# The order of six matmuls in a split product: by half of the tokens instead of by product

**Profiler page.** The page is one execution under the profiler, slowest core; times in us unless marked ns, Lnnn a source line. Parts: engine busy times, 40 slices in busy tenths (PEclk is TensorE's granted clock), DMA queues, the critical chain, the costliest instruction groups (busy, mean ns, idle before and its releaser), DMA issues.

```text
span 2146.6 us, 39281 instructions
## 1 busy us (share of the span) xinstructions
PE 2089.5 (97%) x16369; PEld 2028.2 (94%) x16369; DVE 986.1 (46%) x1295; ACT 639.7 (30%) x903; POOL 139.8 (7%) x146
## 2 busy tenths in 40 slices
PE   8999999999899999999999999999998799999998
PEld 7999999988599999999999999998986799999998
DVE  4575433388655444433444443233455564444332
ACT  5222222222333222222322222223334332222222
POOL 2000002100030000011100000130000110000000
PEclk9999999999999999999999999999999999999999
DMA  5232223354223322233333322333224242232322
GB/s 163 84 93 87 85 85 89 94 136 124 74 69 98 88 85 86 80 91 90 89 88 88 88 85 82 91 84 86 71 58 121 81 123 87 84 87 88 97 83 69
DMA packets 351727, 194.83 MB, mean 91 GB/s; under 512 B 8636, under 2 KB 345758, under 8 KB 351628
## 3 DMA queue, kind: packets, MB, share of 16 engines
q1 hardware_dynamic: 345388, 185.10, 30.1%
q10 hardware_dynamic: 4560, 4.82, 0.7%
q0 software_dynamic: 1696, 3.73, 0.6%
HBM read 177.29 MB, written 8.05 MB: 86 GB/s over the span
## 4 chain that ended last, share of the span: by engine, by line
PE 92%; DVE 3%; ACT 2%; issue 1%; DMA 1%; SPq 1%; POOL 0%; DVEq 0%; ACTq 0%
PE ps L476 83%; PE ps L497 3%; PE ps L1059 1%; PE ps L1321 1%; ACT w_hi L454 1%; PE ps L1068 1%; SPq L878 0%; DMA raw<-in_ffn_w_gate 0%; DVE cv L1629 0%; DVE w_lo L461 0%; PE ps L1175 0%; PE ps L1183 0%; DVE odd_sum L1629 0%; DVE x L1690 0%; DMA raw<-in_conv_w_pw 0%
## 5 line engine op out<-in xcount | busy, mean ns | idle before, releaser
L476 PE MATMUL ps<-xg_hi,w_hi 128*128 128x272 f32 x3344 | 695.8, 289 | 4.3 <-DVE ta L1746 2.2
L476 PE MATMUL ps<-xg_hi,w_lo 128*128 128x272 f32 x3344 | 692.6, 289 | 0.0
L476 PE MATMUL ps<-xg_lo,w_hi 128*128 128x272 f32 x3344 | 689.9, 288 | 0.0
L454 ACT ACTIVATE w_hi<-raw 128x1024 fp32r<-128x1024 f32 x329 | 348.2, 1059 | 1031.0 <-PE ps L476 989.2
L461 DVE TENSOR_TENSOR w_lo<-raw,w_hi 128x1024 fp32r<-128x1024 f32 x329 | 409.1, 1244 | 429.0 <-ACT w_hi L454 428.7
L476 PEld LDWEIGHTS ps<-xg_hi,w_hi 128*128 128x128 f32 x3344 | 526.9, 188 | 8.0 <-issue 3.3
L476 PEld LDWEIGHTS ps<-xg_lo,w_hi 128*128 128x128 f32 x3344 | 525.9, 189 | 0.0
L476 PEld LDWEIGHTS ps<-xg_hi,w_lo 128*128 128x128 f32 x3344 | 522.5, 189 | 0.0
L476 PE MATMUL ps<-h_hi,w_hi 128*128 128x272 f32 x1524 | 316.7, 289 | 6.7 <-DVE x L1896 5.8
L476 PE MATMUL ps<-h_hi,w_lo 128*128 128x272 f32 x1524 | 316.2, 289 | 0.0
L476 PE MATMUL ps<-h_lo,w_hi 128*128 128x272 f32 x1524 | 314.9, 288 | 0.0
(11 more groups left out here) (272 smaller groups left out, 1215.0 us busy)
## 6 DMA issues: line engine op xcount, KB each, us to landing
raw<-in_ffn_w_gate SPq DMA_DIRECT2D x88, 512.0 KB, 3.8
raw<-in_ffn_w_up SPq DMA_DIRECT2D x88, 512.0 KB, 3.8
raw<-in_ffn_w_down SPq DMA_DIRECT2D x64, 512.0 KB, 4.0
raw<-in_gla_w_in SPq DMA_DIRECT2D x25, 512.0 KB, 3.8
raw<-in_ffn_w_down SPq DMA_DIRECT2D x32, 384.0 KB, 3.4
raw<-in_conv_w_pw SPq DMA_DIRECT2D x24, 512.0 KB, 4.4
u_shift<-uext SPq DMA_DIRECT2D x112, 66.0 KB, 2.0
raw<-in_gla_w_out SPq DMA_DIRECT2D x8, 512.0 KB, 4.2
```

Source lines behind the costliest of these rows:

```text
L454: nc.scalar.activation(w_hi[:, n % RING], raw[:, n % RAW], ACT.Copy).then_inc(w_high, 1)
L476: last = nc.tensor.matmul(ps[:, 2 * pair + c, 0:HALF], w[:, r, k, :], a[:, k0 + k, c * HALF:(c + 1) * HALF], start=(k0 + k == 0 and w is w ...
```

**Starting point.**

| what | value |
|---|---|
| time, median of 3 | 2147.18 us (2147.04 to 2148.87) |
| profiled execution, its own time | 2148.33 us |
| its span, first to last instruction | 2146.6 us |
| TensorE matmuls busy (PE) | 2089.5 us, 97%, 16369 instructions |
| TensorE weight loads busy (PEld) | 2028.2 us, 94%, 16369 instructions |
| VectorE busy (DVE) | 986.1 us, 46% |
| ScalarE busy (ACT) | 639.7 us, 30% |
| share of line 476 in the chain that ended last | 83% |
| mean granted TensorE clock | 0.992 of full speed |

**Computes.**

```python
def swiglu_ffn(h, w_gate, w_up, w_down):
    return (jax.nn.silu(h @ w_gate) * (h @ w_up)) @ w_down

def trunk(x, conv_state, gla_state, w):
    ...
    for i in range(DEPTH):
        x = x + 0.5 * swiglu_ffn(rms_norm(x, norm_ffn_pre[i]), ffn_w_gate[i, 0], ffn_w_up[i, 0], ffn_w_down[i, 0])
        h = rms_norm(x, norm_mix[i])
        ...
        x = x + y
        x = x + 0.5 * swiglu_ffn(rms_norm(x, norm_ffn_post[i]), ffn_w_gate[i, 1], ffn_w_up[i, 1], ffn_w_down[i, 1])
    return rms_norm(x, norm_final), jnp.stack(new_conv), jnp.stack(new_gla)
```

**Change tried.** In `slot_products`, within a block k, the loop over the halves moves outside the loop over the three products. Start and stop flags, semaphores, shapes and the number of instructions are the same. `wide_products` and line 1321 are untouched.

```diff
@@ -471,8 +471,8 @@
                     pe.wait_ge(ready[0], ready[1] + k + 1)
                 if halfway is not None and k == nk // 2:
                     halfway()
-                for w, a in ((w_hi, a_hi), (w_hi, a_lo), (w_lo, a_hi)):
-                    for c in range(2):
+                for c in range(2):
+                    for w, a in ((w_hi, a_hi), (w_hi, a_lo), (w_lo, a_hi)):
                         last = nc.tensor.matmul(
                             ps[:, 2 * pair + c, 0:HALF], w[:, r, k, :], a[:, k0 + k, c * HALF:(c + 1) * HALF],
                             start=(k0 + k == 0 and w is w_hi and a is a_hi),
```

**Predicted.** The prediction took the pitch of TensorE's matmuls to bound the kernel. It added nothing for weight loads and +3 us for the one-bank order to the time before, and forecast 2150 us, range 2142 to 2158.

**Outcome.** The edit cost 0.55% of the run time.

The changed kernel takes 2159.99 us, median of 5 (2159.30 to 2160.70), against 2148.86 us for the kernel before on the same chip (2147.04 to 2149.24). The ratio, estimated from the runs of both, is 1.0055, 95% interval 1.0040 to 1.0069: the medians lie 11.1 us apart, and the changed kernel is the slower one.

What follows compares the result with a forecast made beforehand.

Steps and rivals of the forecast that it cites:

- What bounds it: On line 476 TensorE bounds the kernel; only the pitch of 14604 touched matmuls, about 1830 us, can move the end.
- Weight loads: In the reordered matmuls, more weight changes cost and gain nothing, since the trace counts 3344 loads beside 3344 matmuls.
- The one-bank order: Three additions in a row into one PSUM bank, priced from line 1321: 7.7 us at most, +3 us taken.
- The slower case named as the strongest: On the reordered matmuls, 0.53 ns each is a real one-bank price: 2155 us; slower by over 0.2% had chance 0.33.

**Why the prediction was wrong.**

**The cause.** The kernel became 11.1 us slower (2159.99 against 2148.86 us) because TensorE starts a matmul every 126.11 ns instead of every 125.28 ns when three matmuls in a row read the same half of the tokens. 0.83 ns times the 14604 reordered matmuls is 12.1 us. Every kernel that read the halves in threes ran at 126.11 ns, and every one that read them in turn from their own starts ran at 125.28 ns, whatever else was changed in weights, banks or tensors. Repeating a half isn't slow as such: the untouched loop of the last output block reads the first half many times in a row at 126.0 to 126.5 ns, but the second at 125.0 ns. What the runs show to cost is the order of these two halves, three and three.

**What bounds it: right.** The prediction said that only the pitch of the reordered matmuls, the time from one start to the next, can move the end, and counted 14604. The trace of the changed kernel shows the same instructions, and the loss is the pitch times the count.

**Weight loads: right.** It said that nothing is lost when the weight block changes more often, as the trace has a load for each matmul. With four changes per six matmuls instead of two, and the halves in turn, the kernel took 2147.94 us beside 2148.03 us. With one weight block held for all three products the kernel still took 2160.78 us by halves beside 2148.05 us by products. The Trainium skill (TensorE: Matmul & The Clock Gate, section "Step-by-step: what each phase is for") says that TensorE reads weights and moving operand through two independent ports, and that loading the next weights takes no read bandwidth from the running matmul. Every matmul of these kernels has its load, so no run here shows that; what they show is that it doesn't matter whether the block loaded is a new one: with one, two and four changes in six matmuls, and the halves in turn, the pitch was 125.28 ns each time.

**The one-bank order: wrong, and this is the step that failed.** The prediction named one suspect beside the weights, three additions in a row into one PSUM bank, and took its price from the last output block (line 1321, untouched), whose 132 matmuls go into one bank for the first 66 and into the other for the rest: 0.53 ns more per matmul at most, "7.7 us at most", of which it counted 3. Two things were wrong in it.

First, the suspect. With the reads of the changed kernel and the banks in turn the kernel stayed at 2160.56 us (before: 2148.78); with the reads of before and the banks in threes it took 2147.10 us. The bank costs nothing. The prediction listed weights and banks as what the reorder moves, and left out that it also changes the order in which the activations are read, which so stood at nothing and was worth 0.83 ns per matmul.

Second, the size. The last output block is no model of the new order: it reads one half throughout, then the other, and no single pitch holds in it. These rows of the timeline of the kernel before are the first and last of its first 24 matmuls, and the second and last of the next 42, all of the first half; then the second and last of its last 42, all of the second half (start us, us, engine, line, operation, operands):

```profile
2119.38 0.29 PE L1321 MATMUL ps<-h_hi,w_hi 128*128 128x272 f32 x1
...
2122.29 0.29 PE L1321 MATMUL ps<-h_hi,w_lo 128*128 128x272 f32 x1
...
2123.08 0.28 PE L1321 MATMUL ps<-h_lo,w_hi 128*128 128x272 f32 x1
...
2128.12 0.29 PE L1321 MATMUL ps<-h_hi,w_lo 128*128 128x272 f32 x1
...
2131.61 0.29 PE L1321 MATMUL ps<-h_lo,w_hi 128*128 128x272 f32 x1
...
2136.61 0.29 PE L1321 MATMUL ps<-h_hi,w_lo 128*128 128x272 f32 x1
```

The first half goes at 2.91 us / 23 = 126.5 ns and then at 5.04 us / 40 = 126.0 ns, the second at 5.00 us / 40 = 125.0 ns. The prediction averaged them, 125.8 ns, and allowed that interruptions by the transposes explain what that is above 125.3. But inside these stretches there is no interruption, and the first already showed a difference larger than the bound that was drawn. With 126.5 ns throughout, the sum would have been about 1.2 ns times 14604, near 18 us; the measured 0.83 ns lies between that and the average. The new order reads both halves equally often and is still slower than the average of the two, so splitting the block by halves would have given a wider bound and not the right figure.

**The range.** 2142 to 2158 us ends 2 us short of the measured time. The slower case named as the strongest, 2155 us, had the right sign and the wrong cause; it took that average as the most that the order can cost, and the range went only 3 us past it. A small part of the distance is the base: the prediction started from 2147.18 us, the median of three, and the five runs of the kernel before have 2148.86 us. The change itself, 11.1 us, is far from the +3 us that were counted.

**What stays open.** Why the order of the halves counts. Their reads start 1088 bytes apart. With the old order kept and the second half read from 1024 bytes on, the kernel took 2156.16 us beside 2148.06 us, so the start address (or the sixteen columns then read twice) matters even where the halves alternate. Which of the two it is was not separated. A rule that gives all the levels seen, 125.0, 125.28, 125.55, 126.0, 126.11 and 126.5 ns, has not been found.

**What to carry to other kernels.**

A reorder of matmuls changes three streams at once: the weights loaded, the banks written and the activations read; list all three before choosing what to price. In a kernel whose end is set by TensorE's matmuls, read the pitch from start to start over a long stretch: 0.83 ns of it was worth half a per cent here. Where a piece of the same kernel is taken as a model for a new order, split it by what it reads before averaging, and take its slowest uninterrupted stretch as the bound; an estimate it gives only if the new order reads in the same sequence.

**What was unexpected of the hardware.**

The pitch takes few, very exact values. Over 3072 matmuls it was 384.85 or 384.86 us in all five kernels that read the halves in turn from their own starts, and 387.40 to 387.43 us in all five in threes. It didn't depend on which weights were loaded, on the banks or on the tensor that was read.

With the second half read from column 256, one and the same loop ran at two levels within one execution: 385.69 us for 3072 matmuls in one block of the network and 387.42 us in the next. What selects the level at the start of a stretch was not tried.

In the untouched last output block, too, the pitch depends on what ran before it. Its first 24 matmuls took 3.04 us in all five kernels with the halves in turn, and 3.02 us in all five in threes, with the same code. These are the rows of their first and last start in the changed kernel, 2.90 us / 23 = 126.1 ns apart, against 126.5 ns in the kernel before:

```profile
2130.93 0.29 PE L1321 MATMUL ps<-h_hi,w_hi 128*128 128x272 f32 x1
...
2133.83 0.29 PE L1321 MATMUL ps<-h_hi,w_lo 128*128 128x272 f32 x1
```

The pitch is a mean over a fixed rhythm. Read to the nanosecond, the gaps between starts in the long stretches of the kernel before run from about 121 to 129 ns, and the same sequence of 24 gaps, four blocks of 128 rows, comes again and again, to about half a nanosecond; with the halves in threes the sequence is 12 gaps long, two blocks. In the code little but the addresses that are read, of activations and weights, differs from one block to the next. That would fit a dependence on addresses, in kernels where neighbours share no columns, but no run shows it.
